# Four Strassen squares in a row in each feed-forward layer, with rotating PSUM banks

**Trace summary.** How to read it: one execution, slowest core, us unless ns; L and a number is a source line. 1 busy time by engine, 2 the same in 40 slices (tenths; PEclk the granted TensorE clock), 3 DMA queues, 4 the chain that set the end, 5 groups by cost and what they waited for, 6 DMA issues and landing times.

```text
span 1282.2 us, 15428 instructions
## 1 busy us (share of the span) xinstructions
PE 1266.1 (99%) x5957; PEld 1040.1 (81%) x5957; DVE 1004.5 (78%) x1012; ACT 763.0 (60%) x963; POOL 150.3 (12%) x176
## 2 busy tenths in 40 slices
PE   9999999999999999999999999999999999999998
PEld 7888887888888888788778888888888877778886
DVE  6766688887789787766899778888877568998874
ACT  6675575655566555645665555665656567665562
POOL 6141130000110000100400001200001001300000
PEclk9999999999999999999999999999999999999999
DMA  9534496677738654554957869366645534857821
GB/s 330 172 99 165 134 286 224 199 230 252 208 99 280 228 148 166 184 195 164 316 177 226 251 224 263 115 239 215 180 155 178 183 116 158 278 193 225 245 89 75
DMA packets 140951, 252.13 MB, mean 197 GB/s; under 512 B 8224, under 2 KB 59608, under 8 KB 140880
## 3 DMA queue, kind: packets, MB, share of 16 engines
q1 hardware_dynamic: 130432, 229.67, 52.3%
q0 software_dynamic: 10000, 20.37, 8.5%
q10 hardware_dynamic: 448, 1.12, 0.3%
HBM read 250.08 MB, written 1.05 MB: 196 GB/s over the span
## 4 chain that ended last, share of the span: by engine, by line
PE 86%; DVE 9%; ACT 2%; POOL 2%; issue 1%; DMA 1%; DVEq 0%; SPq 0%; ACTq 0%
PE B L1953 15%; PE B L1955 15%; PE B L1954 15%; PE B L2408 7%; PE B L2410 7%; PE B L2409 7%; PE T L1953 4%; PE T L1955 4%; PE T L1954 4%; DVE w_lo L1226 4%; PE T L2433 2%; POOL row_var L583 1%; POOL row_rstd L584 1%; DVE VD L1242 1%; ACT xt_hi L690 1%
## 5 line engine op out<-in xcount | busy, mean ns | idle before, releaser
L1226 DVE TENSOR_TENSOR w_lo<-w_raw,w_hi 128x2048 fp32r<-128x2048 f32 x149 | 342.0, 2297 | 123.5 <-ACT w_hi L677 123.3
L677 ACT ACTIVATE w_hi<-w_raw 128x2048 fp32r<-128x2048 f32 x149 | 285.4, 1918 | 144.5 <-PE B L2410 97.0
L1953 PE MATMUL B<-w_hi,xt_lo 128*128 128x512 f32 x732 | 292.1, 399 | 4.7 <-DVE xt_lo L1251 2.2
L1955 PE MATMUL B<-w_hi,xt_hi 128*128 128x512 f32 x732 | 285.9, 391 | 0.0
L1954 PE MATMUL B<-w_lo,xt_hi 128*128 128x512 f32 x732 | 285.5, 390 | 0.0
L2408 PE MATMUL B<-w_hi,act_lo 128*128 128x512 f32 x440 | 172.6, 392 | 1.5 <-DVE act_lo L1667 1.2
L2410 PE MATMUL B<-w_hi,act_hi 128*128 128x512 f32 x440 | 171.4, 390 | 0.0
L2409 PE MATMUL B<-w_lo,act_hi 128*128 128x512 f32 x440 | 171.3, 389 | 0.0
L1953 PEld LDWEIGHTS B<-w_hi,xt_lo 128*128 128x128 f32 x732 | 137.5, 188 | 38.5 <-issue 6.2
L1955 PEld LDWEIGHTS B<-w_hi,xt_hi 128*128 128x128 f32 x732 | 137.4, 188 | 29.4
L1954 PEld LDWEIGHTS B<-w_lo,xt_hi 128*128 128x128 f32 x732 | 137.6, 188 | 26.1
(11 more groups left out here) (312 smaller groups left out, 1978.1 us busy)
## 6 DMA issues: line engine op xcount, KB each, us to landing
w_raw<-in_ffn_w_down SPq DMA_DIRECT2D x88, 512.0 KB, 4.7
w_raw<-in_ffn_w_gu SPq DMA_DIRECT2D x80, 512.0 KB, 4.9
Z<-in_ffn_w_gu SPq DMA_DIRECT2D x48, 512.0 KB, 5.1
nat<-in_ffn_w_gu SPq DMA_DIRECT2D x24, 512.0 KB, 4.7
QT<-in_ffn_w_gu SPq DMA_DIRECT2D x24, 512.0 KB, 5.6
Z<-in_ffn_w_gu POOLq DMA_DIRECT2D x24, 512.0 KB, 7.7
w_raw<-in_conv_w_in SPq DMA_DIRECT2D x24, 512.0 KB, 4.7
w_raw<-in_w_down SPq DMA_DIRECT2D x22, 512.0 KB, 4.8
```

The lines of the kernel that those rows point to most:

```text
L677: act.activation(whi[home(u)][:, :], raw[slot][:, :], ACT.Copy).then_inc(w_hi, 1)
L1226: dve.tensor_tensor(wlo[home(u)][:, :], src, whi[home(u)][:, :].bitcast(F32), ALU.subtract).then_inc(w_lo, 1)
L1953: pe.matmul(bank[:, :], lo[:, k, x], whi[s][:, c], start=first, stop=False, skip_group_check=more)
L1955: return pe.matmul(bank[:, :], hi[:, k, x], whi[s][:, c], start=False, stop=last, skip_group_check=more)
```

**Timings so far.**

| what | value |
|---|---|
| median of 3 runs | 1283.41 us (1283.17 to 1284.72) |
| profiled execution, its own time | 1284.0 us |
| span of its trace | 1282.2 us |
| TensorE (PE) busy | 1266.1 us (99%), 5957 matmuls and transposes |
| VectorE (DVE) busy | 1004.5 us (78%) |
| ScalarE (ACT) busy | 763.0 us (60%) |
| mean granted TensorE clock | 0.999 of full speed |
| chain that ended last | PE 86%, DVE 9%, ACT 2%, POOL 2% |

**Computes.**

```python
D_MODEL, SEQ, D_FF = 1024, 256, 2816

def swiglu(x, w_gu, w_down):
    gate, up = jnp.split(x @ w_gu, 2, axis=-1)
    return (jax.nn.silu(gate) * up) @ w_down

# first block
    gu = jnp.einsum('bsd,df->bsf', hn, w_gate_up[l])
    act = jax.nn.silu(gu[..., :D_FF]) * gu[..., D_FF:]
    h = h + jnp.einsum('bsf,fd->bsd', act, w_down[l])

# second block, two layers with two of these each
        h = h + 0.5 * rmsnorm_2(swiglu(rmsnorm_2(h, g[0]), ffn_w_gu[l, 0], ffn_w_down[l, 0]), g[1])
        ...
        h = h + 0.5 * rmsnorm_2(swiglu(rmsnorm_2(h, g[4]), ffn_w_gu[l, 1], ffn_w_down[l, 1]), g[5])
```

**Patch.** The three pairs, with a plain block between them, become four squares that follow each other directly, so eight of the eleven blocks go by Strassen's scheme and three are plain: two ahead of the squares and one behind them. The down blocks of a square follow in the next square. Three PSUM banks change roles from square to square. q1 gets a place of its own, T4 is written over T2, and T4 is made by VectorE in all four squares (ADDED_T4 is empty; the helper for the other way is there but not called for T4). SyncE's loads and GpSimd's adding DMAs follow the new order.

The core of the diff:

```diff
-PAIRS = 3
-STEP0 = ("P1", "Da", "P5", "Dn", "P6", "P3", "P7", "P2", "P4", "Na", "Nb")
-STEP = ("P1", "Da", "P5", "P6", "Db", "P3", "P7", "Dn", "P2", "P4", "Na", "Nb")
-LAST = ("Da", "Db", "Dn")
-FFN_OPS = [("N0a", 0), ("N0b", 0), ("N1a", 0), ("N1b", 0)] + [(n, 0) for n in STEP0]
-for _p in range(1, PAIRS):
-    FFN_OPS += [(n, _p) for n in STEP]
-FFN_OPS += [(n, PAIRS) for n in LAST]
+U_FFN = (20, 65, 126, 171, 232)
+U_CIN, U_COUT = 110, 122
+U_K, U_Q0, U_V0, U_Q1, U_V1, U_O = 216, 220, 222, 224, 226, 228
+UNITS = 277
+
+
+SQUARES = 4
+GROUPS = SQUARES + 3
+FFN_OPS = [("N0a", 0), ("N0b", 0), ("N1a", 0), ("N1b", 0)]
+FFN_OPS += [(_n, 0) for _n in ("P1", "P2", "P5", "P6", "P3", "P7")] + [("D0", 0), ("P4", 0), ("D1", 0)]
+for _p in range(1, SQUARES):
+    FFN_OPS += [("P1", _p), ("P5", _p), ("P6", _p), ("P3", _p), ("P7", _p), ("Da", _p - 1), ("P2", _p), ("P4", _p),
+                ("Db", _p - 1)]
+FFN_OPS += [("N2a", 0), ("N2b", 0), ("Da", SQUARES - 1), ("Db", SQUARES - 1), ("DN2", 0)]
 OP = {name: i for i, name in enumerate(FFN_OPS)}
 FFN_UNITS = len(FFN_OPS)
...
-    return {"Da": 3 * p - 1 if p else 0, "Db": 3 * p, "Dn": 3 * p + 1}[name]
+    return {"D0": 0, "D1": 1, "Da": 2 * p + 2, "Db": 2 * p + 3, "DN2": FJ - 1}[name]
+
+
+def is_second(d):
+
+    return d % 2 == 1 and 3 <= d < FJ - 1
...
-        q1 = actn[:, :, 256:512]
+        q1 = work[:, 2048:2560]
...
-              "T3": WB["B12"], "T4": WB["B11"]}
+              "T3": WB["B12"]}
+        WT["T4"] = WT["T2"]
...
-        XB, YB, ZB = T[1], B[4], B[5]
+        ROUND = [(T[1], B[4], B[5]), (B[5], T[1], B[4]), (B[4], B[5], T[1])]
+
+        def square_banks(p):
+
+            return ROUND[p % 3]
+
+        def act_bank(d):
+
+            return square_banks(d // 2 - 1)[0] if is_second(d) else T[0]
...
```

More of the change, by code:

```diff
@@ L171, in act_parts @@
         def act_parts(d):
-            return (ahi1, alo1) if d and d % 3 == 0 else (ahi, alo)
+            return (ahi1, alo1) if is_second(d) else (ahi, alo)
         work = sb("work", [P, 4096])
@@ L404, in up, with down @@
                              (r[:, :, 256:512], gu[:, k0:k0 + 4, j * 256 + FF:j * 256 + FF + 256])])
-                def down(name, p):
+                def down(name, p=0):
                     u, d = u0 + OP[name, p], down_block(name, p)
@@ L411, in next_block @@
                 def next_block(name, reader, p):
-                    if p + 1 < PAIRS or next_gu is not None:
+                    if p + 1 < SQUARES or next_gu is not None:
                         sp.wait_ge(w_lo, u0 + OP[reader, p] - 1)
-                        block_in(name, (p + 1) % PAIRS, w_gu if p + 1 < PAIRS else next_gu)
+                        if name == "B21" and p == 0:
+                            sp.wait_ge(t_ok, sums_ready(f, 0, "T4"))
+                        block_in(name, (p + 1) % SQUARES, w_gu if p + 1 < SQUARES else next_gu)
                 def first_block(name):
@@ L433, in ffn @@
                 first_block("B12")
+                first_block("B21")
                 first_block("B22")
+                down("D0")
+                down("D1")
                 down("Da", 0)
[L436 to L443, removed]
+                next_block("B11", "P1", 0)
+                next_block("B22", "P3", 0)
+                next_block("B21", "P2", 0)
+                next_block("B12", "P7", 0)
+                down("Db", 0)
+                down("Da", 1)
+                for p in range(1, SQUARES):
+                    next_block("B11", "P1", p)
                     next_block("B22", "P3", p)
                     next_block("B12", "P7", p)
[L446 to L450, removed]
+                    if p == 1:
+                        down("Db", 1)
+                        next_block("B21", "P2", p)
+                        down("Da", 2)
+                    elif p == 2:
+                        down("Db", 2)
+                        next_block("B21", "P2", p)
+                        up("N2a")
+                    else:
+                        up("N2b")
+                        next_block("B21", "P2", p)
+                        down("Da", 3)
+                        down("Db", 3)
+                        down("DN2")
             def k_groups(u0, w, cols):
@@ L538, in _, with add_block, add_blocks @@
             pool.dma_start(wpool[:, :, :], a["w_pool"][0].rearrange("g c d -> c g d")).then_inc(in_wpool, 16)
-            def add_block(f, p, w_gu):
-                n = PAIRS * f + p
+            def add_block(name, f, p, w_gu):
+                n = SQUARES * f + p
                 gu = w_gu.rearrange("(k p) f -> p k f", p=P)
-                col = FF + 512 + 768 * p
-                r = WT["T3"].rearrange("p (k c) -> p k c", k=4)
-                pool.wait_ge(t_ok, 3 * n + 1)
-                for i in (0, 2):
-                    pool.dma_start(r[:, i:i + 2, :], gu[:, 4 + i:6 + i, col:col + HALF], accum_op=ALU.add).then_inc(t3_in, 16)
+                col = 512 + 512 * p + (FF if name == "T3" else 0)
+                r = WT[name].rearrange("p (k c) -> p k c", k=4)
+                if name == "T3":
+                    pool.wait_ge(t_ok, sums_ready(f, p, "T1"))
+                else:
+                    pool.wait_ge(w_lo, U_FFN[f] + OP["P6", p] - 1)
+                for i in (0, 2):
+                    pool.dma_start(r[:, i:i + 2, :], gu[:, 4 + i:6 + i, col:col + HALF], accum_op=ALU.add)\
+                        .then_inc(t3_in if name == "T3" else t4_in, 16)
+            def add_blocks(f, w_gu, p0=0):
+                for p in range(p0, SQUARES):
+                    add_block("T3", f, p, w_gu)
+                    if p in ADDED_T4:
+                        add_block("T4", f, p, w_gu)
             def post_gain(b, layer, i):
@@ L612, in _ @@
             pool.dma_start(dist[:, :], a["c_dist"]).then_inc(in_dist, 16)
-            for p in range(PAIRS):
-                add_block(0, p, a["w_gate_up"][0])
-            add_block(1, 0, a["ffn_w_gu_2"][0, 0])
+            add_blocks(0, a["w_gate_up"][0])
+            add_block("T3", 1, 0, a["ffn_w_gu_2"][0, 0])
             row_stat("h3")
-            for p in range(1, PAIRS):
-                add_block(1, p, a["ffn_w_gu_2"][0, 0])
+            add_blocks(1, a["ffn_w_gu_2"][0, 0], 1)
             row_stat("y0")
@@ L629, in _ @@
             row_stat("h5")
-            for p in range(PAIRS):
-                add_block(2, p, a["ffn_w_gu_2"][0, 1])
-            add_block(3, 0, a["ffn_w_gu_2"][1, 0])
+            add_blocks(2, a["ffn_w_gu_2"][0, 1])
+            add_block("T3", 3, 0, a["ffn_w_gu_2"][1, 0])
             row_stat("y2")
@@ L635, in _ @@
             row_stat("h6")
-            for p in range(1, PAIRS):
-                add_block(3, p, a["ffn_w_gu_2"][1, 0])
+            add_blocks(3, a["ffn_w_gu_2"][1, 0], 1)
             row_stat("y3")
@@ L654, in _ @@
             row_stat("h8")
-            for p in range(PAIRS):
-                add_block(4, p, a["ffn_w_gu_2"][1, 1])
+            add_blocks(4, a["ffn_w_gu_2"][1, 1])
             row_stat("y5")
@@ L954, in ffn, with weights @@
                     turned(reader, lambda k: gain + k, u0, lambda t: h_squares(stat, reader, t), k0)
-                def weights(name, p):
+                def weights(name, p=0):
                     split(u0 + OP[name, p])
                 def block(name, p):
-                    u, n = u0 + OP[name, p], PAIRS * f + p
+                    u, n = u0 + OP[name, p], SQUARES * f + p
                     src = OPERAND[name]
-                    ready = {"T1": (t_ok, 3 * n + 1), "T2": (t_ok, 3 * n + 2), "T3": (t3_in, 32 * (n + 1)), "T4": (t_ok, 3 * n + 3)}
-                    act.wait_ge(*((b_in[src], 32 * (n + 1)) if src in WB else ready[src]))
+                    if src in WB:
+                        act.wait_ge(b_in[src], 32 * (n + 1))
+                    elif src == "T3":
+                        act.wait_ge(t3_in, 32 * (n + 1))
+                    elif src == "T4" and p in ADDED_T4:
+                        act.wait_ge(t4_in, t4_added(f, p))
+                    else:
+                        act.wait_ge(t_ok, sums_ready(f, p, src))
                     hi_free(u)
@@ L986, in keep, with square_gate @@
-                def keep(name, p, dst, bank):
+                def square_gate(p, t):
+                    if t == 0:
+                        act.wait_ge(act_ok, 2 * GROUPS * f + 2 * (2 + p))
+                        act.wait_ge(c_ok, 3 * (SQUARES * f + p) + 3)
+                    else:
+                        act.wait_ge(w_used, u0 + OP["P4", p] + 1)
+                    act.activation(gate[:, t, :], square_banks(p)[0][:, :] if t else q1, ACT.Silu,
+                                   scale=RS[:, ST[stat], t:t + 1]).then_inc(gate_ok, 1)
@@ new lines, in keep @@
+                def keep(name, p):
+                    x, _, z = square_banks(p)
+                    dst, bank = {"P1": (q1, x), "P5": (p5, z), "P6": (q2, x)}[name]
+                    if name == "P1" and p == 0:
```

(115 more changed lines are left out.)

175 lines of the change are left out of this document (60 added, 115 removed).

**After the run.** The edit hardly moved the run time (+0.22%).

The changed kernel takes 1286.55 us (median; 1285.16 to 1289.23) against 1283.96 us for the kernel before on the same chip: ratio 1.0022, 95% interval 1.0014 to 1.0029. It is slower by about 2.6 us, where 1277.3 us was forecast.

The account below looks back on a forecast made before the run. TensorE was taken to bound the layers as long as VectorE keeps up. 1283.4 us less 13.7 us of saved matmuls plus 7.6 us of VectorE lag and ScalarE waits gave about 1277.3 us, between 1270 and 1295.

Parts of the forecast that it names:

- TensorE bounds the layer: In the last feed-forward layer's stretch, TensorE was taken as setting the time, busy for all 40.00 us.
- twelve matmuls a layer at 0.228 us: In each of five layers, removing twelve of about 756 matmuls was to save 2.73 us, 13.7 us in all.
- VectorE keeps up: Condition in the feed-forward layers: shortening TensorE's work shortens the layer only if VectorE keeps pace; no separate size given.
- a near tie: In each square, VectorE was to need 30.7 us and TensorE about 31 us.
- can't catch up before the last down blocks: At each layer's start, VectorE's lag plus short ScalarE waits: 2.2 us in three layers, 0.5 us in two, 7.6 us back.
- Waits for ScalarE's halves: Short waits in the layers, counted within the 7.6 us given back; no size of their own.
- The way to the slower side that the prediction named: VectorE paces four squares 1.5 us above TensorE's need, 6 us a layer, about 1300 us; chance of slower 0.28.
- one debt: From first activation product to second square's third product, VectorE's gapless work sum sets TensorE's place; 3.0 to 4.3 us a layer.
- several waits with a price each: Rival for the first square: waits at P2, P5, P7 cost separately, 8.0 + 5.3 + 2.4 = 15.7 us; no chance given.

**Why the prediction was wrong.**

The kernel became 0.22% slower (1286.55 against 1283.96 us) where 0.5% faster was forecast. The main cause: the 13.7 us of matmuls that Strassen's scheme saves came back as 14.5 us of new waits of TensorE, nearly all at the head of the five layers, because VectorE starts each layer late and then works almost without a gap, and does not catch up in the first square. From the first activation product of a layer to the low half of the second square's third product it is busy for all but 0.2 us of 48.8 to 50.8 us (in one layer for all but 1.05 of 51.7 us), and TensorE takes that product 0.15 us later in every layer.

Point by point:

- That TensorE bounds the layer and that twelve matmuls a layer at 0.228 us are worth 13.7 us: right. Sixty matmuls fewer ran, and 10.6 us of busy time went. But the condition beside it, that VectorE keeps up, did not hold at the head of the layers; behind it, where nothing waits, a square takes 30.90 us.
- That a square is a near tie, 30.7 us on VectorE and about 31 us on TensorE: right. Squares follow each other every 30.90 us, and VectorE is busy for 30.84 us of it. (The share that VectorE had to spare before, put at a seventh, was 5.16 of 40.00 us, nearer an eighth; the sum does not use it.)
- That VectorE starts each layer late and can't catch up before the last down blocks: right as a mechanism, wrong in size, and this is the step that failed. It was put at 2.2 us for the three layers that make their second weight sum (T2) in the row and 0.5 us for the other two, 7.6 us with all. Measured, the new waits are 2.5, 3.9 and 3.1 us in the three and 2.5 us in each of the other two, 14.5 us. Waits for ScalarE's halves, which the same figure was to hold, are no part of it: VectorE waited for them for 0.2 us a layer in that stretch. The largest miss is in the two layers whose T2 is made earlier: I took the lag for T2's 2.2 us and little else. But the line in front of the waits is the same there without T2: from the activation product (362.02 us in the second layer) VectorE does the four sums of x, the low half of P1, that of the sums of x, that of P2 and one more activation product, 10.9 us, before it frees the bank of P2. TensorE was through with the plain block and P1 before that, and waited 1.9 us. The line also starts later than the sums of x and the first splits would have it: its first operation waits for ScalarE, which waits 2.2 to 3.95 us for row statistics from GpSimd, in the kernel before as well.
- What I did not count at all: six products in a row at the head, where the kernel before had two down blocks among its first products. A down block gives TensorE 24 matmuls for one split of VectorE, a product only 12; so the head asks more of VectorE just where it is behind. The traces fit this: the kernel before starts the same line in the same way, but after 16.5 to 25.5 us VectorE has caught up and waits for ScalarE, while in the changed kernel it has not within 48.8 to 51.7 us. That the order alone does it was not shown, since the trial that moved the down blocks forward brought gaps of its own.
- The way to the slower side that the prediction named, VectorE pacing every square at a cost of 1.5 us each, is not how it came. With T4 of the last three squares made by a DMA, 33 us of work off VectorE in all, the time fell by 3.2 us only, to 1283.37 us.

That it is one debt and not several waits with a price each was tested twice. With the second plain block in other PSUM banks, so that P2 of the first square had no bank to wait for in four layers, 0.9 us came back. The waits at P2 there fell from 6.6 to 3.4 us (P2's own low half came late too), and the waits at the next products, P5 and P7, grew by 2.5 us. With three short sums of x left out at the head of each layer, work that TensorE is never shown to wait for, 8.2 us came back (1278.38 us, 0.42% under the kernel before): the waits at P2 fell from 8.0 to 1.5 us and the later ones did not grow.

What stays open: a trial that placed the first down block ahead of P2 came out at 1299.37 us. The waits at P2 and P5 moved to later products, but the new order put gaps of 1.5 to 6.0 us a layer into VectorE's line (a ring slot held by the down block, and the load of the next block), so whether an order without these gaps keeps the saving was not shown. Of the 2.4 us that the traced span grew, 0.9 us is the waits less the saving and 0.6 us lies outside the layers; the rest I did not trace.

**What to carry to other kernels.**

Before moving work from the engine that bounds a stage to its feeder, lay the feeder's operations end to end from its latest start and compare that sum with the other engine's need at each point, not only per stage: an average tie loses what the late start costs, once in each layer. Waits behind one feeder that never idles are one sum; freeing a bank shifted most of what it freed to the next wait, and less work ahead of them gave time back (8.2 us here). An earlier start should do the same, but was not tried. When units share a ring, moving a long unit forward also holds its slot longer, so look for new gaps on the feeder before reading the result of a reordering.

**What was not expected of the hardware.**

GpSimd's two operations on one column, which give the row statistics that the first activation product of a layer needs, took 0.31 and 0.57 us at one place of the changed kernel and 3.09 and 2.46 us at another, nine microseconds later:

```profile
346.83 0.31 POOL L636 TENSOR_SCALAR row_var<-row_squares 128x1 f32<-128x1 f32 x1 [26.52 <-ACT junk L746]
347.22 0.57 POOL L637 TENSOR_TENSOR row_rstd<-row_var,minus_half 128x1 f32<-128x1 f32 x1
355.78 3.09 POOL L636 TENSOR_SCALAR row_var<-row_squares 128x1 f32<-128x1 f32 x1 [7.98 <-ACT junk L746]
358.95 2.46 POOL L637 TENSOR_TENSOR row_rstd<-row_var,minus_half 128x1 f32<-128x1 f32 x1
```

In the slow case VectorE ran three additions and subtractions of 2048 columns without a gap (354.29 to 360.99 us), each with two inputs in SBUF, and the second operation ended 0.4 us after the last of them. In the fast case VectorE ran an addition with one input in PSUM until 347.1 us and then stood idle. The slow pair comes ahead of the first activation product in all five layers, of the kernel before too, and VectorE's line starts behind it by way of ScalarE:

```profile
361.44 0.84 ACT L1026 ACTIVATE work<-B,row_rstd 128x256 f32<-128x256 f32 x2 [3.95 <-POOL row_rstd L637]
```

So these statistics are part of VectorE's late start; what an earlier start would give was not tried. The Trainium skill, SBUF — State Buffer, section "SBUF: two separate sides", says that VectorE and GpSimd share one pair of ports, taken as a lock for a whole instruction, by a VectorE operation with two SBUF inputs among others, against a GpSimd operation that reads SBUF. These rows agree: 5.6 us instead of 0.9 us.

With the first down block ahead of P2, TensorE's clock fell for a short time in the second and the fourth layer. The windows view of the fourth:

```profile
838.00:843.00 5.00, 5.00 (x16) 3.93 (x15) 4.53 (x4) 1.18 (x2) 0.00 (x0) 0.66 0.01 3
```

The granted clock is 0.66 as a mean over these 5 us (0.71 from 375.00 to 380.00 us in the second layer). For eight matmuls in a row the starts lie 0.42 us apart instead of 0.228 us, the 1.2 GHz level. TensorE had idled for 1.84 us just before (1.83 us in the second layer). The changed kernel has a wait of 1.90 us at the same place of that layer, and there the clock stayed at 1.00.
